# The gated recurrence moved inside the input projection, and the residual's rows turned inside the memory projection

## What was changed

The order of the projected tiles changes, so that the recurrence's input and gate come first (tiles 0 to 3). The recurrence is cut into pieces, and each piece stands on VectorE behind the split of one weight tile; its eight gate products stand on TensorE behind tiles 4 and 5. The two memory tiles are turned behind tiles 0 and 1 and not ahead of the projection, and ScalarE no longer waits for the rest of the constants first; VectorE scales two of the seven row tiles. The raw rows of x are loaded at the end of the input projection and turned on TensorE between the memory projection's tiles. The recurrence's block is gone; its stores of keys, values and memory are issued at the start of the mLSTM block, and its loads for the mLSTM, with the saving of x, in the block that turns keys and values. The first four turns of the loop over input tiles are written out.

```diff
-T_Q, T_K, T_V, T_O, T_X, T_GL, ...
+T_X, T_GL, T_Q, T_K, T_V, T_O, ...
 # pe_gemm
                     mm.then_inc(w_done[par], 1)
+                    if behind:
+                        behind(RING * it + u)
 # TensorE
+                    for j in range(QT + 1):
+                        turn_rows(j)
+                    def behind(t):
+                        if t == 0:
...
+                            pe.transpose(work[0][:, 0:V_END], vecs, ...)
...
+                            turn_rows(QT + 1)
+                        if t == 1:
+                            pe.wait_ge(vec_out, 2)
+                            turn_rows(QT + 2)
+                        if t in (4, 5):
+                            if t == 4:
+                                pe.wait_ge(w_here, 16 * 8)
+                                pe.wait_ge(conv_done, 1)
+                            k = t - 4
+                            for j in range(2):
+                                if t == 5:
+                                    pe.wait_ge(gates_done, j + 1)
+                                for b, bank_ in enumerate(gate_bank[j]):
+                                    mm = pe.matmul(bank_[:, 0:HALF], lru_w[:, j, k, :],
+                                                   xc[:, k, HALF * b:HALF * b + HALF], start=True, stop=True)
+                                mm.then_inc(lru_mm, 1)
+                        if t == 12:
...          # turns the last states
+                    pe_gemm(pe, "in", NPT, KT, ..., written_out=4, behind_tile=behind)
+                    pe_gemm(pe, "mem", 8, KT, ..., written_out=2, behind_tile=turn_raw)
 # ScalarE
-                            if j == 0:
-                                act.wait_ge(x_here[0], 16)
-                                act.wait_ge(rest_here, 16)
                             inverse_root(j)
-                        if 1 <= j <= len(tiles):
+                        if j - 1 in by_act:
                             scale_rows(j - 1)
...
+                    take_tile(4)
+                    gates(0)
+                    gates(1)
...          # Tanh, Exp; take_tile(6); Sqrt, Gelu; take_tile(8), ...
 # VectorE, in the loop that turns the rows
                         if j == QT + 1:
                             low_parts(2 * j - 2)
                             low_parts(2 * j - 1)
-                            dve.wait_ge(vec_mm, 2)
-                            dve.tensor_copy(vecT[:, :], gemm_big[0][:, 0:V_END]).then_inc(vec_out, 1)
                             split_in(0, 1)
+                            dve.wait_ge(vec_mm, 3)
...
+                            dve.tensor_copy(vecT[:, :], work[0][:, 0:V_END]).then_inc(vec_out, 1)
 # VectorE, the input projection
-                    split_and_take(dve, NPT // RING, split_in, take_in)
+                    for t in range(2, 16):
+                        if t % 2:
+                            take_in((t - 2) // RING, (t - 2) % RING)
+                        split_in(t // RING, t % RING)
+                        if t == 2: softplus_in()
+                        if t == 3: pad_inputs(); conv_tap(0)
+                        if t == 4: conv_tap(1); conv_tap(2)
+                        if t == 5: conv_tap(3); softplus_start()
+                        if t == 6: softplus_terms(...); softplus_end()
+                        if t == 7: gated_input()
+                        if t == 8: gated_twice()
+                        if t == 9: input_scaled()
+                        if t == 10: scan()
+                        if t == 11: sample_steps()
+                        if t == 12: lru_output()
+                        if t == 14: last_rows()
 # SyncE, the block that turns keys and values
+                ...  # mLSTM states
+                sp.dma_start(x_dram, x_flat).then_inc(x_saved, 16)
 # SyncE, the mLSTM block
-                    sp.dma_start(x_dram, x_flat).then_inc(x_saved, 16)
+                    ...  # stores of keys, values, window and memory
                     sp.wait_ge(out_dma, stores[0])
```

More of the change, by code:

```diff
@@ L275, in product, with pe_gemm, turn @@
             return mm
-        def pe_gemm(pe, name, n_tiles, kts, rhs, parts, x_before, width=NT, between=None):
+        def pe_gemm(pe, name, n_tiles, kts, rhs, parts, x_before, width=NT, between=None, written_out=0,
+                    behind_tile=None):
             o2 = stage[name][0] // 2
-            with pe.Fori(0, n_tiles // RING) as it:
+            def turn(it, behind=None):
                 for u in range(RING):
@@ L292, in pe_gemm @@
                     mm.then_inc(w_done[par], 1)
+                    if behind:
+                        behind(RING * it + u)
+            for it in range(written_out):
+                turn(it, behind_tile)
+            if written_out < n_tiles // RING:
+                with pe.Fori(written_out, n_tiles // RING) as it:
+                    turn(it)
         def output_here(eng, name, it, u):
@@ L408, in _ @@
                             sp.dma_start(ring[:, u, :, dst:dst + m], w[:, :, src:src + m]).then_inc(w_loaded[u], 16)
+                        if n == NPT - 3:
+                            sp.wait_ge(lru_done, 1)
+                            for q in range(3):
+                                sp.dma_start(x_tiles[q], xs[q]).then_inc(raw_here[q], 16)
                     w = I["xa_wkv"][0].rearrange("(k p) n -> p k n", p=P)
@@ L432, in _ @@
                     pool.dma_start(vecs[V_PB:V_PB + 2, :], I["phi_b1"][0]).then_inc(vecs_here, 16)
+                    pool.dma_start(lru_state[0:24, :], I["state_rglru_conv"][0].rearrange("b j w -> (b j) w"))\
+                        .then_inc(state_here, 16)
+                    pool.dma_start(lru_state[24:32, :], I["state_rglru_h"][0]).then_inc(state_here, 16)
+                    pool.memset(lru_w[:, :, :, :], 0.0).then_inc(w_zero, 1)
+                    pool.wait_ge(w_zero, 1)
+                    for j, name in enumerate(("lru_wa", "lru_wx")):
+                        for k in range(4):
+                            o = 64 * (k % 2)
+                            pool.dma_start(lru_w[o:o + 64, j, k // 2, o:o + 64], I[name][0, k]).then_inc(w_here, 16)
                 @block.tensor
@@ L438, in _, with turn_rows @@
                     pe.transpose(gemm_big[0][:, 0:KT], vecs[0:KT, :], ident[0:KT, 0:KT]).then_inc(vec_mm, 1)
-                    n = 0
-                    for j, (rows, raw, _, _, _, _) in enumerate(tiles):
-                        pe.wait_ge(x_scaled, j + 1)
+                    def turn_rows(j):
+                        rows, raw = tiles[j][0:2]
+                        pe.wait_ge(x_scaled[j in by_dve], by_dve.index(j) + 1 if j in by_dve else by_act.index(j) + 1)
                         for half in range(2):
+                            n = 2 * j + half
                             if n >= 4:
@@ L455, in _ @@
-                    pe.wait_ge(vec_out, 2)
-                    pe_gemm(pe, "in", NPT, KT, lambda k: [x[:, k, :] for x in hparts], wparts, 0)
-                    pe_gemm(pe, "mem", 8, KT, lambda k: [x[:, k, :] for x in hmparts], wparts, KT, NM)
+                            pe.transpose(work[0][:, 0:V_END], vecs, ident[0:V_END, 0:V_END]).then_inc(vec_mm, 1)
+                            pe.wait_ge(state_here, 32)
+                            for k in range(2):
+                                mm = pe.transpose(work[1][:, 32 * k:32 * k + 32], lru_state[:, P * k:P * k + P],
+                                                  ident[0:32, 0:32])
@@ new lines, in behind, with turn_raw @@
+                        if t == 12:
+                            pe.wait_ge(last_done, 1)
+                            for k in range(2):
+                                pe.transpose(work[0][0:9, P * k:P * k + P], hl[:, k, :], ident)
+                            for k in range(2):
+                                mm = pe.transpose(work[1][0:27, P * k:P * k + P], cl[:, k, :], ident)
+                            mm.then_inc(last_turned, 1)
+                    def turn_raw(q):
+                        if q > QT:
+                            return
+                        pe.wait_ge(raw_here[q], 16)
+                        rows = x_rows[q].stop - x_rows[q].start
+                        for half in range(2):
+                            n = 2 * q + half
+                            if n >= 2:
+                                pe.wait_ge(raw_out, n - 1)
+                            for i in range(4):
+                                k = 4 * half + i
+                                mm = pe.transpose(work[2 + n % 2][:, P * i:P * i + rows],
+                                                  x_tiles[q][:, P * k:P * k + P], ident[0:rows, 0:rows])
+                            mm.then_inc(raw_turned, 1)
@@ L459, in _ @@
+                    pe.wait_ge(vec_out, 1)
+                    pe_gemm(pe, "in", NPT, KT, lambda k: [x[:, k, :] for x in hparts], wparts, 0,
+                            written_out=4, behind_tile=behind)
```

(184 more changed lines are left out.)

318 lines of the change are left out of this document (78 added, 240 removed).

## The program it belongs to

```python
h = rms_norm(x, p['norm_mix'])
pt = split_in(h @ p['w_in'])                       # 24 tiles of 128 columns
mkv = memory_kv(mem_prompt, p)                     # rms_norm(mem) @ xa_wkv, 8 tiles
# recurrence, 256 channels
xc   = conv4(x_lru) + conv_b                       # causal, 4 taps, with a carried state
r, i = sigmoid(xc @ lru_wa + ba), sigmoid(xc @ lru_wx + bx)   # 4 blocks of 64
a    = exp(-8 * softplus(-lru_lambda) * r)
h_t  = a_t * h_{t-1} + sqrt(1 - a_t**2) * i_t * xc_t
yb   = h * gelu(gate)
x = x + mix_out(ya, yb, yc, p)                     # the residual, x untouched
```

## The kernel as it stood

| | us |
|---|---|
| median of 3 runs | 1298.63 (1298.33 to 1304.05) |
| profiled execution | 1304.01 |
| its span | 1302.4 |
| TensorE busy | 1076.7 (83%) |
| VectorE busy | 552.7 (42%) |
| ScalarE busy | 376.5 (29%) |

### Its profile

How to read it: one execution, slowest core, us unless ns; L and a number is a source line. 1 busy time by engine, 2 the same in 40 slices (tenths; PEclk the granted TensorE clock), 3 DMA queues, 4 the chain that set the end, 5 groups by cost and what they waited for, 6 DMA issues and landing times. The chain is left out here.

```text
span 1302.4 us, 24905 instructions
## 1 busy us (share of the span) xinstructions
PE 1076.7 (83%) x8844; PEld 799.6 (61%) x8844; DVE 552.7 (42%) x1603; ACT 376.5 (29%) x852; POOL 207.4 (16%) x338
## 2 busy tenths in 40 slices
PE   3999997597799678999889897699986649998890
PEld 2999997443655467778667765389866623333330
DVE  4433346548267313434443333366534442221126
ACT  6100004531177413434444344202160400000002
POOL 2000000000000352354335505000000011111100
PEclk8999999667599877999999898679998859999995
DMA  7334333740610595886987857212252968999815
GB/s 208 66 81 96 53 98 110 261 118 11 168 36 2 98 240 131 214 214 180 227 211 203 218 154 208 69 33 82 87 188 72 355 230 354 419 420 380 357 75 208
DMA packets 174775, 225.82 MB, mean 173 GB/s; under 512 B 75960, under 2 KB 144552, under 8 KB 165272
## 3 DMA queue, kind: packets, MB, share of 16 engines
q1 hardware_dynamic: 152440, 177.82, 43.7%
q0 software_dynamic: 18112, 44.63, 12.1%
q10 hardware_dynamic: 4128, 2.10, 0.9%
HBM read 242.22 MB, written 22.59 MB: 203 GB/s over the span
## 5 line engine op out<-in xcount | busy, mean ns | idle before, releaser
L1546 POOL DMA_DIRECT2D rawc<-in_cache_nsa_kv x144 | 84.6, 588 | 184.6 <-PE bank L1986 132.5
L3080 PE MATMUL bank<-wgu,memtok 128*64 128x512 f32 x320 | 96.0, 623 | 7.4 <-issue 4.3
L1847 DVE COPY ZTs<-bank 128x512 f32<-128x512 f32 x64 | 44.1, 690 | 105.6 <-PE bank L1912 105.6
L274 PE MATMUL bank<-h_high,w_low 128*128 128x272 f32 x384 | 80.0, 290 | 0.0
L274 PE MATMUL bank<-h_high,w_high 128*128 128x272 f32 x384 | 79.7, 289 | 0.0
L274 PE MATMUL bank<-h_low,w_high 128*128 128x272 f32 x384 | 79.6, 289 | 0.0
L1546 POOL DMA_DIRECT2D ring<-in_cache_nsa_kv x128 | 75.1, 587 | 14.2 <-issue 7.0
L1924 PE MATMUL bank<-ZTs,xT 64*128 64x128 f32 x1024 | 65.4, 282 | 0.9 <-DVE ZTs L1847 0.9
L3080 PEld LDWEIGHTS bank<-wgu,memtok 128*64 128x64 f32 x320 | 30.7, 144 | 54.8 <-issue 54.8
L1924 PEld LDWEIGHTS bank<-ZTs,xT 64*128 64x128 f32 x1024 | 61.3, 194 | 4.4 <-issue 4.2
L1924 PEld LDWEIGHTS bank<-ZTs,w1v 64*128 64x128 f32 x1024 | 59.0, 190 | 7.8 <-issue 7.8
(11 more groups left out here) (615 smaller groups left out, 2215.5 us busy)
## 6 DMA issues: line engine op xcount, KB each, us to landing
wdn<-in_exp_w_down SPq DMA_DIRECT2D x32, 1024.0 KB, 19.0
kv<-in_cache_nsa_kv SPq DMA_DIRECT2D x224, 128.0 KB, 4.3
wgu<-in_exp_w_gate SPq DMA_DIRECT2D x20, 1024.0 KB
wgu<-in_exp_w_up SPq DMA_DIRECT2D x20, 1024.0 KB
rawc<-in_cache_nsa_kv POOLq DMA_DIRECT2D x144, 128.0 KB, 3.0
ring<-in_cache_nsa_kv POOLq DMA_DIRECT2D x128, 128.0 KB, 3.0
ring<-in_w_in SPq DMA_DIRECT2D x44, 256.0 KB, 3.7
xT<-in_exp_w_gate SPq DMA_DIRECT2D x6, 1024.0 KB
```

Of the source, the lines that this page charges most:

```text
L274: mm = pe.matmul(out, a, c[:, at:at + out.shape[1]], start=start and m == 0, stop=stop and m == 2)
L1546: return eng.dma_start(dst[64 * half:64 * half + 64, :, :, :].rearrange("p a c n -> p a (c n)"), cache[bass.ds(page, 1), :, :, kinds, :].r ...
L1847: copy(ZT[:, :, :, 8 * j:8 * j + 8], z_bank(j)[:, :].rearrange("p (u n c) -> p u c n", u=4, c=16)).then_inc(z_out[who], 1)
L3080: mm = pe.matmul(gemm_big[n % 2][half, :].rearrange("p (m f) -> p m f", m=2), XT[:, n % 2, k, half], w[j][:, :, k, :], start=(k == 0), sto ...
```

## On the chip

Faster: a run takes 1.2% less time than it did.

The changed kernel took 1285.55 us (median of 4 runs, 1282.09 to 1290.24), the kernel before 1298.48 us beside it (1298.06 to 1304.05). The ratio is 0.9875, 95% interval 0.9839 to 0.9911: about 13 us, or 1.25%, faster. The two profiled executions lie further apart than the medians (spans of 1280.0 and 1302.4 us), because one was the fastest of its kernel and the other the slowest; what follows is therefore read stage by stage.

A forecast was written before the change was run, and what follows sets the result against it. TensorE was taken to pace the input projection, with the recurrence's block on the path behind the projections. Removing its 33.6 us, less 9, 4, 1 and 2, gains about 18 us: 1281 us, range 1271 to 1291.

The forecast's parts named there:

- The main cause: Recurrence's own block behind the projections, where VectorE, ScalarE and TensorE wait for one another: the change takes 33.6 us off the path.
- The vector pieces: Input projection, VectorE: cost nothing; a split (about 1.9 us) plus the largest piece (some 4) fits TensorE's 6 us per tile.
- the last rows: Recurrence's last rows, turned on TensorE: estimated to cost about 1 us.
- The gate products: TensorE: eight products of 272 columns, at 0.25 us for 128 columns, estimated to cost 4 us.
- Turning the raw rows of x in the memory projection: TensorE, memory projection: four tiles and a small one cost about 9 us, at 1.97 us for eight transposes.
- The front: Start of the input projection: an earlier first product against later memory transposes and a stall, counted as 2 us lost.
- The first product: Start of the input projection, TensorE: comes about 7 us earlier than its 35.33 us.
- the transposes between the tiles: Input projection, TensorE: the memory tiles' transposes, now behind tiles 0 and 1, take 4 us.
- the stall ahead of tile 2: Input projection: VectorE takes the second memory tile and makes its low parts before tile 2's split, stalling about 5 us.
- The clock in the mLSTM block: mLSTM block: it stays as long; its granted clock, 0.50 before, may rise a little.
- The way to a slower kernel: mLSTM block: stores outlasting it by 25 us would give 1306 us; expected to end about 10 us before it; slower 0.05.

## Afterwards

### Why the prediction was right in its sum, and which of its terms missed

The prediction was 1281 us, in a range of 1271 to 1291; measured were 1285.55 us. It expected about 18 us, and about 13 came. The mechanism was right; four terms were off, and one came out by luck.

**The main cause.** The recurrence is a chain between VectorE, ScalarE and TensorE, in which each mostly waits for another. In its own block it kept the kernel for 33.6 us, from 220.01 to 253.60 us, the barrier behind it included. Cut into pieces behind the weight splits, it runs while TensorE works on weight tiles, and only TensorE's own share is paid. Two runs show it. With the same pieces in the same order but all behind the input projection, the kernel took 1309.43 us, slower than before (ratio 1.0073, interval 1.0051 to 1.0095), and the mLSTM block started 24.9 us later. With the recurrence left out altogether, the input projection ended only 4.1 us earlier, once the 1.2 us that were there ahead of it are taken off.

**The vector pieces, expected to cost nothing.** Right: TensorE fell back by 3.7 us over the tiles with the eight gate products and by 0.5 us behind them, where the last rows are turned (forecast: 1 us), and that is all of the 4.1 us by which the projection ended earlier with the recurrence left out.

**The gate products, expected at 4 us.** The 3.7 us are right by luck. The price, 0.25 us for 128 columns, was that of transposes at a granted clock of 0.50. Here the clock was 1.00, where transposes take 0.13 us (eight took 1.03), and by that the products would have come to 2.2 us. But four products of 272 columns took 2.00 us, about 0.24 us for 128 columns. A clock that was too low by half and a kind of instruction that was too cheap by about half cancelled.

**Turning the raw rows of x in the memory projection, expected at 9 us.** Mis-sized. A pair of memory tiles with two turns took 7.5 us and without them 5.76, so one turn is about 0.87 us and the five, one of them small, are about 4.2. The price of 1.97 us for eight transposes was read from a row at 33.71 us in the kernel before, where the granted clock was 0.50, the lower of the two levels (1.2 and not 2.4 GHz):

```profile
29.50:35.30 5.80, 3.56 (x16) 3.17 (x17) 4.23 (x9) 2.69 (x6) 0.00 (x0) 0.50 0.00 0
```

In the changed kernel's memory projection the clock is 1.00, and eight transposes took 1.03 us:

```profile
202.15 1.03 PE L553 MATMUL bank<-cst,yT 128*128 128x128 f32 x8
```

```profile
200.00:210.00 10.00, 10.00 (x88) 10.00 (x87) 4.55 (x7) 2.67 (x6) 0.00 (x0) 1.00 0.71 207
```

(One row doesn't fit: at 13.47 us in the kernel before, eight transposes took 1.97 us and the profile gives 1.00. It gives 1.00 from 0 to 7 us too, while TensorE does nothing, so I don't lean on the clock of that first stretch.) Whoever takes a TensorE duration from one stage to another has to take the clock of both stages with it. The projection lost 5.3 us in all: the other 1.0 us is clock, since its first two tiles ran at 0.72 in the profiled execution and at 0.83 before.

**The front, expected to lose 2 us.** The step was right in kind and too small: it lost 4.84 us by tile 2. The first product came 5.7 us earlier (expected: 7), the transposes between the tiles took about 2.4 us (expected: 4), and the stall ahead of tile 2 was 5.21 us (expected: 5). Left out was the clock. Behind the stall it was low again, and that cost about 1.7 us in tile 2; tile 0, too, took about 1.3 us more than before. The stall has one cause: VectorE takes the last memory tile out of the banks and makes its low parts ahead of the split that TensorE waits for. With that split moved ahead, the stall vanished, tile 2 ran at full clock, and it was done 7.1 us earlier. The Trainium skill, in "TensorE: Matmul & The Clock Gate", section "HAM oscillation — how this bites in real kernels", describes the same pattern with a wait for DMA in place of one for VectorE: a pause between tiles throttles the engine again, and the next tile starts cold. This trace agrees, with 0.76 granted over tile 2 behind the pause of 5.21 us, and 1.00 without it.

**A term that was missing: SyncE.** The prediction gave the block that turns keys and values its old length, and took all of the recurrence's 33.6 us as gone. It grew from 11.34 to 14.92 us, since SyncE now issues the loads of the mLSTM states, the saving of x and eight small stores in it, and a block ends when its last engine does. All others had finished at 232.6 us; SyncE issued until 237.4. In the kernel before, the same eight stores were the end of the recurrence's own block. VectorE was done there at 250.45 us and waited 3.15 us at the barrier while SyncE issued them, until 253.06; first and last:

```profile
250.48 0.26 SPq L336 DMA_DIRECT2D out_h_p<-yT  x1
...
252.76 0.30 SPq L336 DMA_DIRECT2D out_conv_s<-yT  x1
```

So some 2.6 of the 33.6 us were not the chain's, and the change only moved them. With the eight stores issued in the next block, VectorE waited 0.91 us at the barrier and not 5.92.

**The clock in the mLSTM block, expected to rise a little.** It didn't: it was 0.65 over the block before and 0.62 after, and the block took 69.7 us and not 67.8. (The 0.50 of the prediction was read from 250 to 260 us, of which 3.6 us lie ahead of the block.) The block took 69.5 us with tile 2's weights split first, 69.5 with all pieces behind the input projection, 72.1 with the recurrence left out, and 67.8 with the stores issued later. In the changed kernel the clock was 0.50 during its last large products (299 to 304 us), and before it was 0.93 over theirs (314 to 318 us). The last four show the whole difference, changed kernel first:

```profile
298.91 3.67 PE L1223 MATMUL bank<-KM,vws 32*65 32x512 f32 x4
```

```profile
314.42 1.93 PE L1143 MATMUL bank<-KM,vws 32*65 32x512 f32 x4
```

Whether SyncE's issuing has a hand in that wasn't tested, and it stays open.

**The way to a slower kernel, stores that outlast the mLSTM block.** It did not come about, as forecast: SyncE's wait for the stores was over by 270.7 us, it had issued the last of that block's transfers by 295.5 us, and the block ended some 10 us later.

The errors partly cancelled, so that the closeness of the sum is in part luck: the memory projection was priced 3.7 us too high; the front some 3, SyncE 3.6 and the mLSTM block 1.9 us too low. What had to be right for the direction was the length of the block that goes away, and that the chain in it can be hidden; both were.

### What to carry to other kernels

A chain in which three engines wait for one another can be worth nearly its whole length, as here, when its pieces go behind work that another engine limits, and it then costs what that limiting engine has to do itself; count that share, and price it at the clock of the stage it moves into and from the same kind of instruction. When work moves between stages, list for both stages what every engine then does up to the barrier, SyncE's issues included: at 0.3 to 1.1 us each they add up to a stage's length. And in a queue of one engine, put what the pacing engine waits for first; a pause of 5 us ahead of it cost 7.

### What the runs showed of the hardware that was not expected

The issue of a small store, of one form, took 0.28 us or 1.05 us of SyncE (the two `out_h_p` stores, at 231.72 and 234.55 us, while x was being saved and the states loaded); in the kernel before, both took under 0.3 us. The bytes don't tell the two apart (0.5 KB each). The slow issues began 1.1 us after that of the saving of x (2.2 MB), and with the small stores moved, 2 us after it, when large stores took 1.24 us to issue and not 0.45; whether it is the cause wasn't tested.

The same stretch of code, the first two memory tiles behind the same wait of 2.74 us, was granted a clock of 0.72 in one execution and 1.00 in two others (of kernels that differ only in other stages), and took 12.30, 9.63 and 9.62 us; in a fourth, with the recurrence left out, it took 10.93 us at 0.84. A difference of 3 us between two single traces is not evidence unless its stage and clock are looked at.
